# Expert roles by rank of their counts, constant rows in the token buffer, and a shorter slot table on GpSimd

## The edit

Each expert gets a role by its number or the rank of its count: 0 is the first pass, 7 the last, and of 1 to 6 the largest count is "big", the next "twin", the three next "single", the smallest "few". Each role has constant rows and a constant capacity; what exceeds it goes to further single passes behind. The slot table looks the role up in a constant row by comparison with the sorted list `key_at` (which VectorE makes) in place of deriving sizes and starts from the counts. The twin and few passes stand once, with constant semaphore values. SyncE takes the experts of the second, third and fourth pass from the sorted list (`idx_u`). GpSimd issues the token fetch before the counts. The token buffer has 14 blocks in place of 19 to set to zero. `NATIVE` is empty, so that every weight tile is split as before.

```diff
-NBMAX = 18
+NBMAX = 13
+ROW_LAST, ROW_FEW, ROW_FIRST, ROW_TWIN, ROW_BIG, ROW_ONE = 0, 64, 128, 256, 448, 704
+ROLE_ROW = (ROW_BIG, ROW_TWIN, ROW_ONE, ROW_ONE + 128, ROW_ONE + 256, ROW_FEW, ROW_FIRST, ROW_LAST)
+ROLE_CAP = (256, 192, 128, 128, 128, 64, 128, 64)
+NATIVE = ()
...
-    cand = (e >= 1) & (e <= 5)
+    middle = (e >= 1) & (e <= NE - 2)
...
         def pool_table(pool, ch):
-            pool.wait_ge(route_step, 6)
...
+            ch.step(pool.memset(pads, 0.0))
+            pool.wait_ge(route_step, 7)
+            ch.step(pool.tensor_tensor(same, C("iota8").unsqueeze(2).to_broadcast([128, NE, NE]),
+                                       key_at.unsqueeze(1).to_broadcast([128, NE, NE]), ALU.subtract))
+            ch.step(pool.tensor_scalar(same, same, 0.0, None, ALU.is_equal))
+            pool.tensor_tensor(role[:, 1], same, C("roles", 128, NE, NE).unsqueeze(1).to_broadcast([128, NE, NE]), ALU.mult)
+            ch.step(pool.tensor_tensor(same, same, C("roles", 128, 0, NE).unsqueeze(1).to_broadcast([128, NE, NE]), ALU.mult))
+            for m in (4, 2, 1):
+                ch.step(pool.tensor_tensor(role[:, :, :, 0:m], role[:, :, :, 0:m], role[:, :, :, m:2 * m], ALU.add))
+            row, cap = role[:, 0, :, 0], role[:, 1, :, 0]
...
         def sp_experts(sp):
-            n2, nq = passes(sp)
-            with sp.Fori(0, nq + 2) as j:
-                e = sp.value_load(ctl[0:1, bass.ds(j + 2, 1)], min_val=0, max_val=NE - 1)
+            by_count = lambda i: sp.value_load(idx_u[0:1, 0, i:i + 1], min_val=0, max_val=NE - 1)
+            sp.wait_ge(route_step, 7)
+            one_pass(twin_pass(), by_count(1))
+            one_pass(few_pass(), by_count(5))
+            one_pass(single_pass(0, FEW_WHOLE), by_count(2))
+            ns = passes(sp)
+            with sp.Fori(1, ns) as i:
+                e = sp.value_load(ctl[0:1, bass.ds(i, 1)], min_val=0, max_val=NE - 1)
+                one_pass(single_pass(i), e)
+            one_pass(big_pass(ns), by_count(0))
+            one_pass(last_pass(ns), NE - 1)
...
         def pool_experts(pool, ch):
...
-            pool_counts(pool, ch)
-            n2, nq = passes(pool)
             pool.wait_ge(scattered, 96)
             pool.sem_inc(yb_free[0], 1)
             pool.wait_ge(tok_turned[0], 1)
-            pool.dma_start(hsn[0], tok[256:384, :]).then_inc(tok_in[0], 16)
-            pool.dma_start(hsn[1], tok[192:320, :]).then_inc(tok_in[1], 16)
+            pool.dma_start(hsn[0], tok[ROW_TWIN + 64:ROW_TWIN + 192, :]).then_inc(tok_in[0], 16)
+            pool.dma_start(hsn[1], tok[ROW_TWIN:ROW_TWIN + 128, :]).then_inc(tok_in[1], 16)
             pool.sem_inc(yb_free[1], 1)
+            pool_counts(pool, ch)
...
         def pe_experts(pe):
             pe_pass(pe, first_pass())
-            n2, nq = passes(pe)
-            with pe.Fori(1, n2 + 1) as p:
-                pe.wait_ge(hsl_made[0], 2 * p + 2)
-                pe.wait_ge(hsl_made[1], 2 * p)
-                pe_pass(pe, twin_pass(p))
...
+            pe.wait_ge(hsl_made[0], 4)
+            pe.wait_ge(hsl_made[1], 2)
+            pe_pass(pe, twin_pass())
+            pe.wait_ge(hsl_made[0], 6)
+            pe.wait_ge(hsl_made[1], 4)
+            pe_pass(pe, few_pass())
+            ns = passes(pe)
+            with pe.Fori(0, ns) as i:
+                pe.wait_ge(hsl_made[0], 2 * i + 6)
+                pe.wait_ge(hsl_made[1], 6)
+                pe_pass(pe, single_pass(i))
...
```

More of the change, by code:

```diff
@@ L108, in constants @@
     e = np.arange(NE)
-    cand = (e >= 1) & (e <= 5)
-    cols["key_mul"] = np.tile(np.where(cand, 8.0, 0.0), (128, 1))
-    cols["key_add"] = np.tile(np.where(cand, 0.0, -1000.0) - e, (128, 1))
-    cols["last_shift"] = np.tile(np.where(e == NE - 1, 64.0, 0.0), (128, 1))
+    middle = (e >= 1) & (e <= NE - 2)
+    cols["key_mul"] = np.tile(np.where(middle, 8.0, 0.0), (128, 1))
+    cols["key_add"] = np.tile(np.where(middle, 0.0, -1000.0) - e, (128, 1))
+    cols["roles"] = np.tile(np.array(ROLE_ROW + ROLE_CAP), (128, 1))
     cols["small"] = np.tile(np.array([EPS, 1.0, 0.0]), (128, 1))
@@ L293, in backbone_step @@
         rk = area([128, TT, NE])
-        bb = area([128, 12, NE])
+        pads = area([128, 3, 2 * NE])
+        more = area([128, 4, NE])
         wk = area([128, 2, TT, NE])
@@ L297, in backbone_step @@
         e2 = area([128, TT, 2])
-        eid = area([1, 16, 2 * NE])
+        role = area([128, 2, NE, NE])
+        spare = area([128, TT, NE])
+        eid = area([1, NE, NE])
         assert top[0] <= XRAW[0]
@@ L303, in backbone_step @@
         rkc = area([128, 4, NE])
-        bc = area([128, 7, NE])
+        bc = area([128, 3, NE])
         hsn = [area([128, D], 0), None]
@@ L1928, in dve_route @@
             for v in range(RING - OUT_LAST + 1, RING):
-                dve_unit_lo(dve, v)
+                dve_unit_lo(dve, v, first_pass())
             dve.wait_ge(hn_turned, 8)
@@ L1951, in pool_table @@
-            bc3 = lambda x: x.unsqueeze(1).to_broadcast([128, TT, NE])
[L1952 to L1956, removed]
-            pool.wait_ge(route_step, 6)
-            pool.tensor_scalar(big, key, key_top[:, 0:1], None, ALU.is_equal)
@@ L1959, in pool_table @@
[L1959 to L2008, removed]
@@ L2009, in pool_table @@
-            ch.step(pool.tensor_scalar(rk, rk, 0.0, None, ALU.is_ge))
+            key_at = bc[:, 2, :]
+            count, rank = rkc[:, 3, :], rkc[:, 0:3, :]
+            bc3 = lambda x: x.unsqueeze(1).to_broadcast([128, TT, NE])
+            same = role[:, 0]
+            x, y, z = (pads[:, i, NE:2 * NE] for i in range(3))
+            x1, x2, far, base = (more[:, i, :] for i in range(4))
+            ch.step(pool.memset(pads, 0.0))
+            pool.wait_ge(route_step, 7)
+            ch.step(pool.tensor_tensor(same, C("iota8").unsqueeze(2).to_broadcast([128, NE, NE]),
+                                       key_at.unsqueeze(1).to_broadcast([128, NE, NE]), ALU.subtract))
@@ new lines, in pool_table @@
+            ch.step(pool.tensor_tensor(far, count, cap, ALU.subtract))
+            pool.tensor_scalar(x, far, 0.0, None, ALU.is_gt)
+            pool.tensor_scalar(x1, far, 128.0, None, ALU.is_gt)
+            ch.step(pool.tensor_scalar(x2, far, 256.0, None, ALU.is_gt))
+            ch.step(pool.tensor_tensor(x, x, x1, ALU.add))
+            ch.step(pool.tensor_tensor(x, x, x2, ALU.add))
+            pool.tensor_tensor(rk, rank, bc3(cap), ALU.subtract)
+            pool.tensor_tensor(spare, rank, bc3(row), ALU.add)
@@ new lines, in pool_table @@
+            ch.step(pool.tensor_tensor(y, x, pads[:, 0, NE - 1:2 * NE - 1], ALU.add))
+            pool.tensor_scalar(rk, rk, 0.0, None, ALU.is_ge)
+            pool.tensor_tensor(base, row, cap, ALU.add)
+            ch.step(pool.tensor_tensor(z, y, pads[:, 1, NE - 2:2 * NE - 2], ALU.add))
+            ch.step(pool.tensor_tensor(y, z, pads[:, 2, NE - 4:2 * NE - 4], ALU.add))
+            ch.step(pool.tensor_tensor(far, y, x, ALU.subtract))
+            ch.step(pool.tensor_scalar(far, far, 128.0, float(ROW_MORE), ALU.mult, ALU.add))
@@ L2010, in pool_table @@
+            ch.step(pool.tensor_tensor(far, far, base, ALU.subtract))
             ch.step(pool.tensor_tensor(rk, rk, bc3(far), ALU.mult))
-            ch.step(pool.tensor_tensor(rk, rk, bc3(near), ALU.add))
-            ch.step(pool.tensor_tensor(rk, rk, rank, ALU.add))
+            ch.step(pool.tensor_tensor(rk, rk, spare, ALU.add))
             for kk in range(2):
@@ new lines, in pool_counts @@
+            pool.tensor_scalar(ctl_f[0:1, 0:1], upto[:, NE - 1:NE], 3.0, None, ALU.add)
+            pool.tensor_copy(ctl_f[0:1, 1:3], key_at[:, 3:5])
+            pool.tensor_scalar(ctl_f[0:1, 11:12], upto[:, NE - 1:NE], 2.0, None, ALU.add)
+            ch.step(pool.tensor_tensor(eid, C("iota8", 1).unsqueeze(2).to_broadcast([1, NE, NE]),
+                                       upto.unsqueeze(1).to_broadcast([1, NE, NE]), ALU.subtract))
+            ch.step(pool.tensor_scalar(eid, eid, 0.0, None, ALU.is_ge))
@@ L2051, in pool_pick @@
+            for m in (4, 2, 1):
+                ch.step(pool.tensor_tensor(eid[:, :, 0:m], eid[:, :, 0:m], eid[:, :, m:2 * m], ALU.add))
+            ch.step(pool.tensor_scalar(ctl_f[0:1, 3:11].unsqueeze(2), eid[:, :, 0:1], float(NE - 1), None, ALU.min))
+            pool.tensor_copy(ctl[:, 0:12], ctl_f[:, 0:12]).then_inc(route_step, 1)
         def pool_pick(pool, ch):
-            over, near = bb[:, 0, :], bb[:, 7, :]
-            ch.step(pool.tensor_scalar(over, near, -FAR, None, ALU.add))
@@ L2054, in pool_pick @@
             for kk in range(2):
-                last = pool.tensor_tensor(slf[:, :, kk:kk + 1], wk[:, kk, :, 0:1],
-                                          over[:, 7:8].unsqueeze(1).to_broadcast([128, TT, 1]), ALU.subtract)
+                last = pool.tensor_scalar(slf[:, :, kk:kk + 1], wk[:, kk, :, 0:1], FAR, None, ALU.add)
             ch.step(last)
```

(209 more changed lines are left out.)

51 lines of the change are left out of this document (10 added, 41 removed).

## The program it belongs to

```python
def _moe_swiglu(h, router_w, router_b, w_gu, w_down):
    logits = jnp.einsum('btd,de->bte', h, router_w) + router_b
    top_val, top_idx = lax.top_k(logits, TOP_K)          # TOP_K = 2, N_EXPERTS = 8
    top_w = jax.nn.softmax(top_val, axis=-1)
    combine = jnp.sum(jax.nn.one_hot(top_idx, N_EXPERTS) * top_w[..., None], axis=-2)
    out = jnp.zeros(h.shape, jnp.float32)
    for e in range(N_EXPERTS):                            # D_FF_EXPERT = 1792
        out = out + combine[..., e:e + 1] * _swiglu(h, w_gu[e], w_down[e])
    return out
```

## The kernel as it stood

| | us |
|---|---|
| time, median of 3 runs (1450.94 to 1451.85) | 1451.8 |
| the profiled execution's own time | 1450.4 |
| its span | 1448.8 |
| TensorE (PE) busy | 1334.4 (92%) |
| VectorE (DVE) busy | 900.7 (62%) |
| ScalarE (ACT) busy | 725.5 (50%) |
| GpSimd (POOL) busy | 243.8 (17%) |
| DMA traffic | 340.32 MB, mean 235 GB/s |

### One profiled run, no edit

The page is one execution under the profiler, slowest core; times in us unless marked ns, Lnnn a source line. Parts: engine busy times, 40 slices in busy tenths (PEclk is TensorE's granted clock), DMA queues, the critical chain, the costliest instruction groups (busy, mean ns, idle before and its releaser), DMA issues.

```text
span 1448.8 us, 20518 instructions
## 1 busy us (share of the span) xinstructions
PE 1334.4 (92%) x6707; PEld 1087.0 (75%) x6707; DVE 900.7 (62%) x1212; ACT 725.5 (50%) x1141; POOL 243.8 (17%) x310
## 2 busy tenths in 40 slices
PE   6999889999999999998889996998799999999885
PEld 2866468999999879986567775886577888888763
DVE  0425557363333385224876885867999999655696
ACT  1323555233333353323435674556878888544583
POOL 1010000070000003203420682402700000000020
PEclk9999999999999999999999998999999999999998
DMA  9796673469444424447665779967999999956691
GB/s 340 234 308 224 218 233 119 117 222 344 121 128 121 129 73 117 132 146 246 219 213 181 260 276 312 348 220 256 366 340 368 371 370 369 353 187 189 230 350 43
DMA packets 253840, 340.32 MB, mean 235 GB/s; under 512 B 15870, under 2 KB 209692, under 8 KB 253628
## 3 DMA queue, kind: packets, MB, share of 16 engines
q1 hardware_dynamic: 241354, 299.57, 63.0%
q0 software_dynamic: 12160, 39.65, 7.4%
q10 hardware_dynamic: 242, 0.01, 0.0%
HBM read 317.62 MB, written 20.50 MB: 233 GB/s over the span
## 4 chain that ended last, share of the span: by engine, by line
PE 70%; DVE 12%; issue 6%; POOL 4%; ACT 4%; DMA 3%; SPq 1%; DVEq 0%; ACTq 0%; POOLq 0%
PE PS L2434 18%; PE PS L514 14%; PE PS L2442 9%; PE PS L490 7%; PE PS L492 7%; PE PS L491 7%; DVE wlo L2139 2%; PE PS L639 2%; DMA raw<-in_ada_w 1%; DMA BIG<-in_poolm 1%; ACT whi L2135 1%; DMA raw<-in_w_in_a 1%; PE PS L664 1%; PE PS L2407 1%; DVE BIG L1652 1%
## 5 line engine op out<-in xcount | busy, mean ns | idle before, releaser
L466 DVE TENSOR_TENSOR wlo<-raw,whi 128x1024 fp32r<-128x1024 f32 x130 | 168.0, 1318 | 225.5 <-ACT whi L463 225.2
L2139 DVE TENSOR_TENSOR wlo<-BIG,whi 128x1024 fp32r<-128x1024 f32 x192 | 237.2, 1253 | 53.3 <-ACT whi L2135 50.9
L2135 ACT ACTIVATE whi<-BIG 128x1024 fp32r<-128x1024 f32 x192 | 200.6, 1056 | 52.8 <-PE PS L2434 34.0
L2434 PE MATMUL PS<-whi,Hh 128*128 128x512 f32 x560 | 225.1, 402 | 0.5 <-DVE Hl L2269 0.4
L2434 PE MATMUL PS<-wlo,Hh 128*128 128x512 f32 x560 | 220.4, 393 | 0.0
L490 PE MATMUL PS<-Hh,whi 128*128 128x384 f32 (+1 forms) x624 | 208.2, 334 | 2.4 <-DVE wlo L466 1.1
L2139 DVE TENSOR_TENSOR wlo<-raw,whi 128x1024 fp32r<-128x1024 f32 x144 | 174.0, 1222 | 57.1 <-ACT whi L2135 55.0
L492 PE MATMUL PS<-Hh,wlo 128*128 128x384 f32 (+1 forms) x624 | 207.0, 332 | 0.0
L491 PE MATMUL PS<-Hl,whi 128*128 128x384 f32 (+1 forms) x624 | 207.0, 332 | 0.0
L2135 ACT ACTIVATE whi<-raw 128x1024 fp32r<-128x1024 f32 x144 | 151.1, 1057 | 63.5 <-PE PS L2442 26.1
L463 ACT ACTIVATE whi<-raw 128x1024 fp32r<-128x1024 f32 x130 | 133.7, 1052 | 77.0 <-DMA raw<-in_w_in_a 64.3
(11 more groups left out here) (451 smaller groups left out, 2115.5 us busy)
## 6 DMA issues: line engine op xcount, KB each, us to landing
raw<-in_moe_w_gu SPq DMA_DIRECT2D x224, 256.0 KB, 6.3
BIG<-in_moe_w_gu SPq DMA_DIRECT2D x224, 256.0 KB, 6.4
raw<-in_ada_w SPq DMA_DIRECT2D x96, 512.0 KB, 5.1
BIG<-in_moe_w_down SPq DMA_DIRECT2D x80, 512.0 KB, 7.5
raw<-in_ffn_w_gu SPq DMA_DIRECT2D x44, 512.0 KB, 4.8
raw<-in_w_in_c SPq DMA_DIRECT2D x32, 512.0 KB, 4.0
raw<-in_moe_w_down SPq DMA_DIRECT2D x32, 512.0 KB, 7.4
scr_tok<-BIG POOLq DMA_DIRECT2D x26, 512.0 KB, 11.0
```

The lines of the kernel that those rows point to most:

```text
L466: self.eng.tensor_tensor(wlo[:, s, :], raw[:, s, :], whi[:, s, :].bitcast(f32), ALU.subtract).then_inc(lo_made, 1)
L2135: act.activation(whi[:, slot(v), :], moe_raw(v), ACT.Copy).then_inc(hi_made, 1)
L2139: dve.tensor_tensor(wlo[:, slot(v), :], moe_raw(v), whi[:, slot(v), :].bitcast(f32), ALU.subtract).then_inc(lo_made, 1)
L2434: last = pe.matmul(PS[:, 6 * b + c % 2, :], lhs, wt[:, s, 512 * k:512 * k + 512], start=(q == 0 and k == 0 and i == 0), stop=(q == 3 and k ...
```

## On the chip

The kernel now needs 0.91% less time.

| | before | after |
|---|---|---|
| median, us | 1451.8 | 1438.3 (1436.86 to 1440.7, 4 runs) |
| ratio, after to before | | 0.9909 (95%: 0.9892 to 0.9926) |
| profiled execution's own time / span, us | 1450.4 / 1448.8 | 1440.7 / 1439.0 |
| GpSimd (POOL) busy, us | 243.8 | 211.1 |

The kernel is 13.5 us faster. The profiled execution is the slowest of the four.

The account below looks back on a forecast made before the run. The prediction held that GpSimd's control work stalls TensorE at the turn to the second pass: 12.2 us idle plus about 2.5 us of lowered clock, less 0 to 3, 14 us or so, giving 1438 us, range 1434 to 1442.

Parts of the forecast that it names:

- TensorE stands at the turn from the first to the second pass: At this turn GpSimd's control work holds TensorE: 11.5 us waiting for tokens, while ScalarE waits 14.8 us for weights.
- The sum: From 860 to 890 us: 12.2 us idle plus about 2.5 us of lowered clock, less 0 to 3, 14 or so.
- The deduction: 0 to 3 us taken off the gain for weight loads that now run against scatter and fetch.
- The gain carries to the end: The second pass, ten matmuls a weight tile, is TensorE's; loads get ahead again, so 14 us or so lasts.
- Both waits must go: At the turn, TensorE's 11.5 us for tokens and ScalarE's 14.8 us for weights must both vanish, and both do.
- The table takes about 25 us: GpSimd's table of where each token goes: about half the operations, some wider, 25 us instead of 42.
- The fetch moves some 25 us forward: Second pass's token fetch: 13 + 2 + 13 - 3, about 25 us earlier; tokens land near 853, before they are wanted.
- The reorderings: Before the second pass: fetch no longer behind 13 us of counts; SyncE reads the expert about 808 us, not after 870.1.
- the early expert: SyncE reads the second pass's expert about 808 us, instead of only after the counts end at 870.1.
- the weights' share: At the turn, loads stop until the expert is known (DMA share 0.00 in 860 to 870); ScalarE waits 14.8 us.
- the five zero stores less: These dropped stores fall where TensorE is busy and bring nothing.

## Review

### Why the prediction held, and what it took for a cause

The main cause: GpSimd's slot table, which says where each token goes, became short. It took 14.6 us in place of 42.2, and with that the tokens and the weights of the second expert pass were both released before TensorE and SyncE wanted them. With the table drawn out to 44 us and all the rest of the change kept, the kernel took 1448.1 us, ratio 0.998 to the kernel before. With the short table and both reorderings undone (the counts ahead of the token fetch, SyncE waiting for the counts) it took 1436.7 us, ratio 0.990, as good as the whole change.

Below, "the stretch" runs from the first pass's first matmul over weights to the issue of the store of that pass's output, and times with a plus count from its start.

The prediction's points one by one:

- **TensorE stands at the turn from the first to the second pass, for tokens and for weights.** Right. In the trace before it was busy 17.75 of the 30 us from 860 to 890, after it 29.9.
- **The sum: 12.2 us of idle time and 2.5 us of lowered clock, less 0 to 3 us, so 14 us.** Right. The stretch took 79.3 us before and 64.7 after; the kernel gained 13.5 us. The deduction was not needed.
- **The gain carries to the end.** Right in the main: behind the first pass the changed kernel's profiled execution took 2.1 us more in the second pass and 1.3 us less in the rest. No run shows the 2.1 us to be the change's: from the first pass's store to the second's it was 106.4 us in the kernel before and 108.5 in the changed one, but three variants of the kernel before, with its second pass, took 107.0, 108.0 and 108.3.
- **Both waits must go.** Right, and shown on the long table: with the weights released early alone the kernel before took 1452.2 us, with the fetch put ahead of the counts alone 1454.3, with both 1445.8, against 1451.1 us of the unchanged kernel beside them.
- **The table takes about 25 us.** This is the step that was mis-sized: it took 14.6. The estimate took half the operations at the mean price of the kernel before, and some more for wider ones. The table went from 72 operations to 32, which at the same mean (0.59 us) would be 19 us. And the mean mixed two prices. In the kernel before, a chained operation on 128 x 8 elements took 0.20 us while VectorE did short work or none, and 1.15 to 1.3 us beside a split of a weight tile, as these lines of GpSimd and then of VectorE show:

```profile
814.74 0.20 POOL L1976 TENSOR_TENSOR BIG<-BIG 128x8 f32<-128x8 f32 x1
...
815.27 0.25 POOL L1979 TENSOR_SCALAR BIG<-BIG 128x6 f32<-128x6 f32 x1
815.61 1.15 POOL L1980 TENSOR_TENSOR BIG<-BIG 128x8 f32<-128x8 f32 x1
816.84 1.29 POOL L1981 TENSOR_TENSOR BIG<-BIG 128x8 f32<-128x8 f32 x1
818.21 1.28 POOL L1982 TENSOR_TENSOR BIG<-BIG 128x8 f32<-128x8 f32 x1
819.57 0.23 POOL L1983 TENSOR_SCALAR BIG<-BIG 128x1 f32<-128x1 f32 x1
```

```profile
815.48 3.95 DVE L2139 TENSOR_TENSOR wlo<-BIG,whi 128x1024 fp32r<-128x1024 f32 x3 [1.35 <-ACT whi L2135]
819.89 0.42 DVE L2299 TENSOR_TENSOR BIG<-BIG,PS 128x256 f32<-128x256 f32 x1 [0.47 <-ACT BIG L2214]
```

  Three splits, three slow operations. VectorE takes up the first pass's splits 2.8 us into the stretch, at 815.5 us before and 819.3 after. Until then each table had done 27 operations, in 9.4 and 10.2 us. The other 45 of the kernel before ran among the splits and took 32.8 us; the changed kernel had 5 left, which took 4.4. So what went was the part that ran among the splits, at 0.73 us an operation.
- **The fetch moves some 25 us forward and the tokens land near 853 us.** It moved 32.2 us, from 872.70 to 840.52. The prediction named no term for the landing of the scatter, which the fetch waits for: in the changed kernel it went out 8.6 us after the last scatter had been issued. Neither miss cost anything. With a table 10.4 us longer the tokens would have landed by about 858 us (an estimate: 840.5 + 10.4 + 7.5), still before TensorE wanted them at 870.5.
- **The reorderings counted as causes.** The prediction's account moved the fetch by 13 us for the counts and gave the early expert the weights' share. With the short table neither is needed. The counts alone put back ahead of the fetch left the stretch at 64.7 us (1439.9 us, ratio 0.993, its interval overlapping the change's own), and SyncE made to wait for them as well left it there too. Since the counts run while the scatter lands, their place moved the fetch by only 4.6 us there (+28.6 against +24.0), and both are long before +54, when TensorE wants the tokens. In the kernel before, whose weight loads stood still there, it moved the fetch by 11.2 us (+60.0 to +48.8).

What the runs did not settle: how much of the 27.6 us the splits' effect alone is worth, since no run took the same operations with and without splits beside them. The change also shortened the counts, from 13.2 us to 7.2 (8.0 with the counts ahead of the fetch); no run tried that alone, but with 13.2 they would still have ended near +32, before SyncE's first load of the second pass at +41.6 (an estimate from these rows). The constant passes without a loop and the five zero stores less were not tried by themselves; no run shows a gain left over for them. The drawn-out table gave a stretch of 76.3 us, 1.7 more than the kernel before with both reorderings, and its fetch went out 2.2 us later in the stretch (+55.3 and +53.1 us).

The Trainium skill, "SBUF — State Buffer", section "SBUF: two separate sides", says that a VectorE operation with two SBUF inputs and a GpSimd operation that reads SBUF exclude each other on a shared port pair for the whole instruction. The split reads two SBUF tiles, and the lines above agree: 1.15 to 1.29 us beside it, 0.20 without. The VectorE product at 819.89 us reads one of its inputs from PSUM, and the GpSimd operations of 128 x 1 elements beside it took 0.19 us.

### What to carry to other kernels

When an engine stands at a hand-over, list every release that it needs there and the time at which each is wanted; taking one forward shows nothing while the other still comes late. Here both hung on one piece of work, the table, and once that was short both came early enough. So shorten the common root before reordering what hangs on it. Price small GpSimd operations by what VectorE does beside them, not by their mean, and compare executions by a stretch inside the trace when whole runs scatter more than the effect.

### What the runs showed of the hardware

- The first of two fetches of 512 KB took 5.4 us from issue to TensorE with the queues just started (DMA share 0.58 over those 10 us) and 7.4 to 7.7 us among weight loads in three kernels (1.08 in one of them).
- Six scatters of 128 rows went out 1.25 to 2.5 us apart. The fetch that waits for them went out 7.7 to 10.1 us after the last had been issued in the five kernels with weight loads beside it, and 4.5 us after in the kernel where SyncE was issuing none.
- TensorE's granted clock was 0.50 of full speed (1.2 of 2.4 GHz) from 870 to 880 us before the change, where TensorE was busy 1.84 us and stood idle from 866.7 to 878.2, and 1.00 after the change, where there was no idle stretch. The 16 transposes of 128 columns behind the idle stretch took 0.42 us at median, against 0.27 for all 72 of that kernel.
- The kernel before ran from 1444.88 to 1454.55 us in 25 runs on one chip. The mean granted clock was 0.985 in the fastest, 0.977 in the slowest and 0.973 to 0.985 over all.
